# An eight-core decoder trunk: the first projections of the program are reordered, so that branch C of the first half-sequence runs first, from activations without the adaLN shift

**Trace summary.** One profiled execution on the slowest core, in us unless ns is written; L12 is line 12 of the kernel. 1 busy time (PEld: TensorE's weight loads), 2 busy tenths in 40 slices (PEclk: granted clock), 3 DMA queues, 4 the chain that ended last, 5 costly groups with the idle time before them and its releaser, 6 DMA issues.

```text
span 2376.9 us, 44012 instructions; the slowest of 8 cores (2374.9 to 2376.9 us)
## 1 busy us (share of the span) xinstructions
PE 2317.3 (97%) x14244; PEld 1296.1 (55%) x14244; DVE 1625.9 (68%) x3285; ACT 855.8 (36%) x1601; POOL 117.5 (5%) x211
## 2 busy tenths in 40 slices
PE   2999999999999999999999999999999999999997
PEld 1444446666644445666654444566664444466665
DVE  4675676866767667776676667776676766778775
ACT  3343233433324324343233333343333433334334
POOL 0000000000000000000000000000000000000002
PEclk9999999999999999999999999999999999999999
DMA  9964565654455355564454546455554444544453
GB/s 227 182 109 73 83 124 94 104 92 82 84 98 88 70 89 100 95 105 82 81 91 75 105 70 112 76 90 102 94 89 72 72 72 71 107 77 74 70 100 117
DMA packets 55469, 225.58 MB, mean 95 GB/s; under 512 B 14992, under 2 KB 23056, under 8 KB 31952
## 3 DMA queue, kind: packets, MB, share of 16 engines
q0 software_dynamic: 26928, 192.43, 48.3%
q1 hardware_dynamic: 28320, 30.35, 4.4%
HBM read 405.14 MB, written 12.00 MB: 175 GB/s over the span
## 4 chain that ended last, share of the span: by engine, by line
PE 95%; DMA 2%; DVE 2%; issue 1%; ACT 0%; DVEq 0%; SPq 0%; POOL 0%; ACTq 0%; POOLq 0%
PE bk L542 65%; PE bk L692 14%; PE bk L710 8%; PE bk L592 5%; DMA sb_slot<-wa 1%; PE bk L737 1%; PE side L556 1%; DMA sb_xT<-xp 1%; PE bk L641 1%; PE bk L655 1%; DVE sb_tmp L1215 0%; DVE sb_tmp L928 0%; ACT sb_tmp L848 0%; PE side L699 0%; DVE sb_xT L1300 0%
## 5 line engine op out<-in xcount | busy, mean ns | idle before, releaser
L542 PE MATMUL bk<-sb_hT,sb_slot 128*128 128x512 bf16 (+2 forms) x8960 | 1658.8, 338 | 1.4 <-DVE sb_tmp L928 0.7
L542 PEld LDWEIGHTS bk<-sb_hT,sb_slot 128*128 128x128 bf16 x8960 | 873.0, 98 | 687.6 <-issue 6.1
L861 ACT ACTIVATE sb_tmp<-bk 128x512 f32<-128x512 f32 (+2 forms) x480 | 247.2, 515 | 694.9 <-PE bk L542 633.0
L1215 DVE SCALAR_TENSOR_TENSOR sb_tmp<-sb_tmp,bk 128x512 f32<-128x512 f32 (+2 forms) x480 | 277.3, 582 | 299.6 <-PE bk L692 257.0
L710 PE MATMUL bk<-sb_mg,sb_slot 128*128 128x512 bf16 (+2 forms) x1088 | 196.3, 343 | 0.0
L1321 POOL DMA_DIRECT2D sb_slot<-wm x160 | 85.2, 533 | 1930.4 <-PE bk L542 1402.9
L710 PEld LDWEIGHTS bk<-sb_mg,sb_slot 128*128 128x128 bf16 x1088 | 106.4, 98 | 88.7
L814 ACT ACTIVATE sb_tmp<-sb_zbuf,sb_colsT 128x512 f32<-128x512 f32 (+2 forms) x80 | 58.3, 729 | 225.6 <-DVE sb_zbuf L1074 225.6
L692 PE MATMUL bk<-sb_yB,sb_slot 128*128 128x384 bf16 (+2 forms) x640 | 137.8, 338 | 0.0
L692 PE MATMUL bk<-sb_yC,sb_slot 128*128 128x384 bf16 (+2 forms) x640 | 137.8, 338 | 0.0
L692 PE MATMUL bk<-sb_yA,sb_slot 128*128 128x384 bf16 (+2 forms) x640 | 137.8, 338 | 0.0
(11 more groups left out here) (134 smaller groups left out, 1730.0 us busy)
## 6 DMA issues: line engine op xcount, KB each, us to landing
sb_slot<-wm POOLq DMA_DIRECT2D x160, 1024.0 KB, 10.1
sb_slot<-wa POOLq DMA_DIRECT2D x22, 1024.0 KB, 9.7
sb_xT<-xp SPq DMA_DIRECT2D x2, 2048.0 KB, 14.4
sb_xT<-wa SPq DMA_DIRECT2D x2, 2048.0 KB, 29.7
yp<-sb_xT SPq DMA_DIRECT2D x4, 1024.0 KB, 11.6
sb_xT<-xp SPq DMA_DIRECT2D x2, 1536.0 KB, 25.4
sb_lnv<-lnv SPq DMA_DIRECT2D x8, 256.0 KB, 13.2
yp<-sb_xT SPq DMA_DIRECT2D x4, 512.0 KB, 3.4
```

Source lines behind the costliest of these rows:

```text
L542: ins = e.matmul(bk, weights(kc), self.hT[:, kc, c0:c0 + wd], start=kc == 0, stop=kc == KC - 1)
L861: e.activation(out=gt[:, 0:n], in_=got("bank", "p_gt", *k)[:, 0:n], func=AF.Tanh, scale=0.5).then_inc(S["gt"], 1)
L1215: e.scalar_tensor_tensor(out=gt[:, 0:n], in0=gt[:, 0:n], scalar=1.0, in1=got("bank", "p_br", *k)[:, 0:n], op0=ALU.add, op1=ALU.mult).then_ ...
```

**Timings so far.**

| what | value |
|---|---|
| time, median of 3 runs | 2380.17 us (2380.06 to 2505.14) |
| the profiled execution's own time | 2378.65 us |
| its span, slowest core | 2376.9 us (cores 2374.9 to 2376.9) |
| PE busy | 2317.3 us, 97% of the span |
| DVE busy | 1625.9 us, 68% |
| ACT busy | 855.8 us, 36% |
| GpSimd busy | 117.5 us, 5% |
| DMA | 225.58 MB, mean 95 GB/s |
| chain that ended last | PE 95%, DMA 2%, DVE 2%, issue 1% |

**Reference program.**

```python
def _layer(x, c, ...):                       # x (8, 2048, 1024); 4 layers
    mod = jax.nn.silu(c) @ w_ada + b_ada
    shift, scale, gate = jnp.split(mod[:, None, :], 3, axis=-1)
    h = _rmsnorm(x, norm_g) * (1 + scale) + shift
    p = h @ w_in
    a_b, a_c, a_h, a_g, b_u, b_v, b_g, c_x, c_g, m_a, m_b, m_c = jnp.split(p, IN_SPLITS, axis=-1)
    y_a = a_b * short_conv(a_c * a_h) * jax.nn.silu(a_g)
    v = _layernorm(jax.nn.gelu(b_v), lnv_g, lnv_b)
    y_b = _spatial_gate(jax.nn.gelu(b_u), v, sgu_w, sgu_b) * jax.nn.silu(b_g)
    pm, pool_new = _multiscale_pool(c_x, pool_prev, start)      # trailing means of 2, 4, 8, 16 rows, less c_x
    y_c = (pm @ pool_w + pool_b) * pool_scale * jax.nn.silu(c_g)
    merged = (jax.nn.sigmoid(m_a) * (y_a @ w_branch[0]) + jax.nn.sigmoid(m_b) * (y_b @ w_branch[1])
              + jax.nn.sigmoid(m_c) * (y_c @ w_branch[2]))
    return x + gate * (merged @ w_out), ...
```

**Patch.** Branch C's weights of the first half (`T_CX`, `T_CG`) become fills 3 and 4 of the slots, behind adaLN tiles 2 and 3 (the scale), with adaLN tiles 0 and 1 (the shift) behind them. All four adaLN tiles now go through the slots, and GpSimd's queue no longer waits for x. The sync queue loads columns 0 to 511 of x in two pieces and columns 512 to 1023 in four, the latter once `T_CX` has landed; mask, biases and state follow once the V weights have.

PE opens with the c_x products of columns 0 to 511 on the normalised and scaled x (no shift), ten products of 512 columns from a tile of ones into a bank that nobody reads (`WARM`), the c_g products of those columns, then the same of the second tile. In between it does adaLN tiles 0 and 1 and 32 products of one column (`p_bc`) that give the shift's share of c_g. The c_g products of the second tile are made on hT without the shift too; then DVE and ACT write hT anew with the shift, and the V projection begins. The four pooling products of each tile (`p_yc`) are spread over the V blocks. The second half adds 32 products of one column (`p_bx`) for the pooling state that is an output. DVE's Newton root of the first two tiles becomes Ln and Exp on ACT. The old place of branch C in this half is empty; all else of the kernel is as before.

```diff
+        self.first_norm(0)
+        self.ada(0, 2)
+        self.ada(0, 3)
+        self.first_hat(0)
+        for g in range(4):
+            self.first_cx(0, g)
+        self.first_norm(1)
+        f = self.use("m", 0, 0, T_CG)
+        for g in range(4):
+            self.group("p_cg", (0, 0, g, 0), ("cg_raw", g), (f,))
+            self.mark("cg_raw", g)
+        self.first_hat(1)
+        for g in range(4):
+            self.first_cx(1, g)
+            self.mark("cxo", 0, 0, g)
+        self.ada(0, 0)
+        self.ada(0, 1)
+        self.group("p_bc", (), ("bc",), (f,), ring="side")
+        self.mark("bc")
+        for g in range(4):
+            self.group("p_cg", (0, 0, g, 1), ("c_si", 0, 0, g, 1), (f,))
+        for ti, g in FIRST_GATES:
+            self.mark("c_si", 0, 0, g, ti)
+        for ti in range(2):
+            for kc in range(KC):
+                self.mark("hf_dve" if kc < H_DVE else "hf_act", ti, kc)
         for l in range(self.nl):
             for h in range(2):
                 self.unit(l, h)
 
     def ada(self, l, t):
...
+        def pooled_product(k, n):
+            l, h, g, ti = k
+            bk = bank("p_yc", *k)
+            e.wait_ge(*at("pm", *k))
+            e.matmul(bk[:, 0:n], self.pwb[:, l * 4 + g, :], got("pm", "pm", *k)[:, 0:n], start=True, stop=True).then_inc(S["p_yc"], 1)
+
...
-        mean_square(0, 0, 1, range(KC), "side")
         e.wait_ge(*at("scb"))
...
-        for t in range(4):
-            ada(0, t)
+        ada(0, 2)
+        ada(0, 3)
+
+        wx, wg = slot("m", 0, 0, T_CX), slot("m", 0, 0, T_CG)
+
+        def first_gate(ti, g):
+            c0, n, n_p = TILES[0][ti]
+            bk = bank("p_cg", 0, 0, g, ti)
+            project(bk[:, 0:n], lambda kc: wg[:, (g * 8 + kc) * 128:(g * 8 + kc + 1) * 128], c0, n).then_inc(S["p_cg"], 1)
+
+        e.wait_ge(*landed("m", 0, 0, T_CX))
+        e.wait_ge(*at("hp_dve", 0, H_DVE - 1))
+        e.wait_ge(*at("hp_act", 0, KC - 1))
+        for g in range(4):
+            bk = bank("p_cx", 0, 0, g, 0)
+            project(bk[:, :], lambda kc: wx[:, (kc * 4 + g) * 128:(kc * 4 + g + 1) * 128], 0, 512).then_inc(S["p_cx"], 1)
+        warm = self.rings["bank"][RINGS["bank"] - 1]
+        for _ in range(WARM):
+            e.matmul(warm[:, :].rearrange("p (a b) -> p a b", a=4), self.ones[:, :], self.ones[:, :].unsqueeze(1).broadcast_to([128, 4, 128]), start=True, stop=True)
+        mean_square(0, 0, 1, range(4), "side")
+        e.wait_ge(*landed("m", 0, 0, T_CG))
+        first_gate(0, 0)
+        first_gate(0, 1)
+        mean_square(0, 0, 1, range(4, KC), "side")
+        first_gate(0, 2)
+        first_gate(0, 3)
+        bks = [bank("p_cx", 0, 0, g, 1) for g in range(4)]
+        for kc in range(KC):
+            e.wait_ge(*at("hp_act", 1, kc))
+            for g in range(4):
+                ins = e.matmul(bks[g][:, :], wx[:, (kc * 4 + g) * 128:(kc * 4 + g + 1) * 128], self.hT[:, kc, 512:1024], start=kc == 0, stop=kc == KC - 1)
+                if kc == KC - 1:
+                    ins.then_inc(S["p_cx"], 1)
+        first_gate(1, 0)
+        ada(0, 0)
+        ada(0, 1)
+        first_gate(1, 1)
+        bk = bank("p_bc", ring="side")
+        e.wait_ge(*at("hf_dve", 0, 0))
+        for c in range(4):
+            for kc in range(KC):
+                ins = e.matmul(bk[:, c:c + 1], wg[:, (c * 8 + kc) * 128:(c * 8 + kc + 1) * 128], self.shb[:, kc:kc + 1], start=kc == 0, stop=kc == KC - 1)
+        ins.then_inc(S["p_bc"], 1)
+        first_gate(1, 2)
+        first_gate(1, 3)
...
+                        pooled_product((0, 0, blk % 4, blk // 4), 512)
...
+                    bk = bank("p_bx")
+                    e.wait_ge(*landed("m", l, h, T_CX))
+                    for c in range(4):
+                        for kc in range(KC):
+                            ins = e.matmul(bk[:, c:c + 1], w[:, (kc * 4 + c) * 128:(kc * 4 + c + 1) * 128], self.shb[:, kc:kc + 1], start=kc == 0, stop=kc == KC - 1)
+                    ins.then_inc(S["p_bx"], 1)
...
+        def first_norm(ti):
+            c0, n, n_p = TILES[0][ti]
             for kc in range(KC):
                 square(0, 0, ti, kc)
-        for t in (2, 3):
-            e.wait_ge(S["wq_in%d" % t], 16)
-            e.activation(out=self.wq[t - 2][:, 0:2048].rearrange("p (a b) -> p a b", a=2), in_=self.xT[:, 4 * t - 8:4 * t - 6, HALF:SEQ], func=AF.Copy).then_inc(S["wqa"], 1)
-        e.wait_ge(*at("mod", 0, 1))
...
+        first_norm(0)
+        first_hat(0, range(H_DVE, KC))
+        first_cx(0)
+        first_norm(1)
+        first_hat(1, range(KC))
+        e.preload_act_table_set("silu_and_others")
+        first_cx(1)
+        first_h(0)
+        e.wait_ge(*at("bc"))
+        for ti, g in FIRST_GATES:
+            first_gate(ti, g)
+        first_h(1)
+        e.preload_act_table_set("gelu_apprx_tanh_and_others")
 
...
+        def first_hat(ti):
+            c0, n, n_p = TILES[0][ti]
+            e.wait_ge(*at("rstd_first", ti))
+            for kc in range(KC):
+                e.tensor_tensor(out=self.xT[:, kc, HALF + c0:HALF + c0 + n], in0=self.xT[:, kc, c0:c0 + n], in1=self.rstd[:, c0:c0 + n], op=ALU.mult).then_inc(S["xh"], 1)
...
+        first_hat(0)
+        modulation(0, 2)
+        modulation(0, 3)
+        for kc in range(H_DVE):
+            e.wait_ge(*at("xh", 0, kc))
+            e.tensor_scalar(out=self.hT[:, kc, 0:512], in0=self.xT[:, kc, HALF:HALF + 512], scalar1=self.gsP[:, kc:kc + 1], scalar2=None,
+                            op0=ALU.mult).then_inc(S["hp_dve"], 1)
+        for g in range(4):
+            pooled(0, 0, g, (0,))
+        raw_gate(0)
+        raw_gate(1)
+        first_hat(1)
+        raw_gate(2)
+        raw_gate(3)
+        pooled(0, 0, 0, (1,))
         modulation(0, 0)
         modulation(0, 1)
-        for t in (2, 3):
-            e.wait_ge(S["wq_in%d" % t], 16)
-            e.tensor_copy(out=self.wq[t - 2][:, 2048:4096].rearrange("p (a b) -> p a b", a=2), in_=self.xT[:, 4 * t - 6:4 * t - 4, HALF:SEQ]).then_inc(S["wqd"], 1)
-            modulation(0, t)
-        for kc in range(4):
-            e.wait_ge(*at("hx", 0, 0, 0, kc))
-            e.tensor_scalar(out=self.hT[:, kc, 0:512], in0=got("tmp", "hx", 0, 0, 0, kc)[:, :], scalar1=self.gsP[:, kc:kc + 1], scalar2=self.modT[:, 0, kc, 0:1],
-                            op0=ALU.mult, op1=ALU.add).then_inc(S["h"], 1)
-        for kc in range(KC):
-            scaled(0, 0, 1, kc)
+        e.wait_ge(*at("mod", 0, 1))
+        step(e.tensor_copy(out=self.shb[:, :], in_=self.modT[:, 0, 0:8, 0]), "d_mod")
+        first_h(0)
+        e.wait_ge(*at("p_bc"))
+        e.tensor_copy(out=self.bc[:, :], in_=got("side", "p_bc")[:, 0:4]).then_inc(S["bc"], 1)
+        for g in range(1, 4):
+            pooled(0, 0, g, (1,))
+        first_h(1)
...
-            if k == ("a", 0, 0):
-                e.wait_ge(S["x_in1"], 16)
             if k == ("m", 0, 0, T_V):
-                e.wait_ge(S["wq_in3"], 16)
+                e.dma_start(out=self.pwb[:, 0:4, :], in_=d["poolw"][:, 0:4, :]).then_inc(S["pw0_in"], 16)
             src = d["wa"][k[1], k[2], :, :] if k[0] == "a" else d["wm"][k[1], k[3], :, :]
             e.dma_start(out=self.slots[f % NSLOT][:, :], in_=src).then_inc(self.w_in[f % NSLOT], 16)
             if k == ("m", 0, 0, T_A):
                 e.dma_start(out=self.wsT[:, :, :], in_=d["sguw"][0, :, :, :]).then_inc(S["ws_in"], 16)
-            if k == ("m", 0, 0, T_A + 2):
...
-        e.dma_start(out=self.colsT[:, :], in_=d["cols"][:, :]).then_inc(S["cols_in"], 16)
-        for ti in range(2):
-            e.dma_start(out=self.xT[:, :, 512 * ti:512 * ti + 512], in_=xp[:, :, 512 * ti:512 * ti + 512]).then_inc(S["x_in%d" % ti], 16)
-        for t in (2, 3):
-            e.dma_start(out=self.xT[:, 4 * t - 8:4 * t - 4, HALF:SEQ], in_=d["wa"][0, t, :, :].rearrange("p (a b) -> p a b", a=4)).then_inc(S["wq_in%d" % t], 16)
+        for name, q in (("x_lo", 0), ("x_hi", 4)):
+            e.dma_start(out=self.xT[:, q:q + 4, 0:512], in_=xp[:, q:q + 4, 0:512]).then_inc(S[name], 16)
+            if q == 0:
+                e.dma_start(out=self.colsT[:, :], in_=d["cols"][:, :]).then_inc(S["cols_in"], 16)
+        e.wait_ge(*self.landed("m", 0, 0, T_CX))
+        for q in range(4):
+            e.dma_start(out=self.xT[:, 2 * q:2 * q + 2, 512:1024], in_=xp[:, 2 * q:2 * q + 2, 512:1024]).then_inc(S["x_q%d" % q], 16)
+        e.wait_ge(*self.landed("m", 0, 0, T_V))
         e.dma_start(out=self.mask[:, :], in_=d["mask"][:, :]).then_inc(S["mask_in"], 16)
         e.dma_start(out=self.ident[:, :], in_=d["ident"][:, :]).then_inc(S["ident_in"], 16)
...
```

More of the change, by code:

```diff
@@ L196, in sum_of, with first_norm, first_hat, first_cx @@
             self.mark("p_sq", l, h, ti, kc)
[L198 to L201, removed]
+    def first_norm(self, ti):
+        self.squares(0, 0, ti, range(KC))
+        self.take("side", "p_ms", (0, 0, ti), ("ln_first", ti))
+        for kc in range(KC):
+            self.mark("p_sq", 0, 0, ti, kc)
```

(190 more changed lines are left out.)

55 lines of the change are left out of this document (31 added, 24 removed).

**Forecast.** TensorE, busy without a gap from the first V product, was taken to bound the kernel, so the opening sets the gain: -29.4 + 10.8 - 1.1 + 1 = -18.7 us, 1.5 us given back, forecast 2363 us, range 2357 to 2372.

**Outcome.** The edit hardly moved the run time (+0.42%).

The changed kernel takes 2390.88 us, median of 6 runs, against 2380.57 us for the kernel before, a ratio of 1.0042 with a 95% interval of 1.0029 to 1.0055: slower by about 10 us, where 2363 us was forecast. The profiled execution's span is 2387.6 us on its slowest core, against 2376.9 us.

A forecast was written before the change was run, and what follows sets the result against it.

The forecast's parts named there:

- when x lands: Opening loads: with both queues running from the start, the first x half lands near 16 us.
- the c_x weights: Opening loads on GpSimd's queue: branch C's first-projection weights land near 28 us, after adaLN 3 near 22.
- Norm, scale and cast: First x tile before c_x: normalising takes 4.90 us; with scale and cast it meets the c_x weights near 28 us.
- the first c_x product: Opening on TensorE: c_x of the first tile starts near 28 us and ends near 38.
- V's start: End of the opening: V starts at 66.5 us, 10.8 us later than in the kernel before.
- the stretch from the end of the second c_x to V: Second c_x ends near 56 us; TensorE does second c_g, adaLN 0 and 1 and bias products to about 66.
- Removed at branch C's old place: Branch C's place from 128.80 to 158.16 us goes away, saving 29.4 us.
- The 32 one-column products: Second half: added products for the pooling state cost 1 us, priced like an adaLN tile.
- The V stage: V products: 2.8 us less from faster matmuls, 1.7 us more for eight pooling products, about 15.5 us.
- the 1.5 us given back for branch B behind branch A: Branch B follows branch A at once, with VectorE's tail of A before it: 1.5 us of gain given back.
- The forecast's way to no gain: Opening: loads contend more than their rates, second tile's norm chain slips, V near 85 us, 2380 to 2382 us.
- the 9 us of the forecast: V's weight load: its slot is free only when the second c_x ends near 56 us; it lands near 65.

**Why the prediction was wrong.**

**The step that failed: when x lands.** The forecast let both queues run from the start and put the first half of x at 16 us, about twice the 6.3 us that it takes alone, so as if each queue got half of the DMA engines. It landed at 38.65 us. Between 20 and 28 us the engines served 163 packets of weights and 162 of x, one for one, but 7.4 KB against 1.9 KB, and x had 16.0% of their time. The Trainium skill, "DMA: Bandwidth & Descriptors", section "Queues, rings and completion order", says that a DMA engine goes round its queues packet by packet; the equal counts here agree. The total was about right: three weight tiles and 1.7 MB of x and constants were through at 31.3 us, the c_x weights forecast for 28. Who got the bandwidth was wrong, and the one that mattered got the small part. Norm, scale and cast then took 14.1 us from x to the first c_x product (branch C's first projection) at 52.78 us (28 forecast), with the c_x weights in place for 21 us.

**This is the main cause of the slowdown, shown by changing only the loads.** With every weight load held until the first half of x was there, and adaLN 0 and 1 until the second was, V started at 79.7 us instead of 94.4, and the kernel took 2374.0 us instead of 2390.9, or 0.9975 of the kernel before (0.9965 to 0.9986) instead of 1.0042: 16 us by the ratios. No instruction that computes was touched. With both holds let go one piece of x earlier V started at 74.5 us and the kernel took 2369.9 us (0.9956), so 19.9 of the 27.9 us by which V missed the forecast came back. With nothing held but weight packets of 2 KB instead of 8, the packets stayed one to one (649 to 652) and x landed at 25.2 instead of 38.65 us: it is the size of the packets, at equal turns, that made x late. That run took 2386.8 us, and holding the weights for the first half of x alone gave 2387.1 us, neither clear of the changed kernel's noise: in both the second half of x was starved instead, and its last quarters were there over 20 us after they were asked for.

**The rest of the sum, and the account.** The time follows V's start, 94.4 against 66.5 us forecast, 27.9 us. Of these x's landing is 22.7 us, norm, scale and cast 2.1 (14.1 against 12), and the stretch from the end of the second c_x to V 3.6 (14.1 against 10.5); from the first c_x product to the end of the second c_x it took 0.5 us less than forecast. Removed at branch C's old place: 29.4 us forecast, 30.2 measured with an adaLN tile that only moved. The 32 one-column products: 1 us forecast, 0.95 measured. Two small terms were wrong and cancelled, which was luck. The V stage, 15.5 us forecast, took 17.2 on the slowest core, as V's first 16 products took 5.3 us instead of 3.8, with a mean granted clock of 0.90 over the stage; on the other seven cores it took 15.5. And the 1.5 us given back for branch B behind branch A were not paid: it began without a wait. In all, the profiled execution became 10.7 us longer where the forecast had it 17.2 shorter: again 27.9 us.

**The forecast's way to no gain came near in number, not in cause.** It had V near 85 us and 2380 to 2382 us, outside the range, from loads that contend more than their rates and a late second tile. The rates were about right, and what was late was the first tile, by the division between the queues. That could have been read ahead of time in the trace of the kernel before: 63 to 62 packets between 26 and 30 us, at 72.5% and 26.3% of the engines.

**What the turns do not explain.** Even with the early holds V started at 74.5 us, 8 us after the forecast. Two parts can be named. Loading x before the weights costs the overlap that the forecast assumed: the first c_x started at 34.3 us and not 28, and the second ended 5.4 us late. And V's weights can only be asked for when the second c_x has released the slot; they took 11.6 us there (12.7 us in the changed kernel), not the 9 us of the forecast. The change had put 128 KB of pooling weights in front of them in the same queue: between 64 and 66 us it moved 91 packets of under 2 KB at 47 GB/s, and between 70 and 72 us V's large ones at 229 GB/s. All this is read from traces; neither a fifth slot nor the pooling weights behind V's, which would test it, was tried.

**What to carry to other kernels.**

When two queues share the DMA engines, price each by packets: one to one in number here, so the transfer with the short rows got the short end, 16% of the time. Before moving a load beside another, ask which of the two the next stage needs, and hold the other back until the last piece is about to land; count the packets of each queue in a stretch of the trace where both were busy. A hold on one stage's loads moves the collision to the next stage, so follow every load up to the point where TensorE has no more gaps.

**What the runs showed of the hardware.**

In stretches where both queues had work throughout, the turns were even and did not depend on the size of packets: 163 to 162 at 7.4 and 1.9 KB, 63 to 62 at 8.3 and 4.0 KB, 649 to 652 at 1.8 KB each. Cutting weight tiles into four DMAs changed the queue's share of the bytes from 80% to 50%. A byte of the cast loads in GpSimd's queue cost more than one of x: for 1.19 MB each, the weights took 67.6% of the engines' time and x 34.2%. With the loads held for x, a GpSimd load that met idle engines had its first packets 1.7 and 2.4 us after its issue; in the changed kernel, where it was issued at 1.56 us, none had come by 6 us.
